# A two-layer encoder on eight cores: column sums, broadcasts, and two DVE operations of the attention loop take other places in the order of issue

## What was changed

Group 1's sum of squares is split as in groups 2 to 4 (parts 0 to 3 added by GpSimd, 4 to 7 by VectorE, then one sum of both). The squares of groups 2 to 4 are placed earlier, and `n_col` and `n_bc` of these groups stand behind gates 3 and 5 in place of 4 and 6 (`put(.., 2, ..)` and `put(.., 4, ..)`, counted from 0). GpSimd waits for `xs1_0` in place of `xs1_1` before it issues the loads of `wbg` 4 to 7. In the prologue `b_htr`, `b_ktr`, `b_h` and the statistics `b_s(17)` and `b_s(18)` move. In the loop `b_h` and `b_fin` change: `b_h` stands where `b_fin` stood, and `b_fin` stands ahead of the last `b_av` and `b_norm`.

```diff
--- before.py
+++ after.py
@@ -351,17 +351,17 @@
         if kc == 0:
             S.act(sa[:, 0:n], x, AF.Square, [xk], [sak])
             return
-        if j >= 2 and kc == 4:
+        if j and kc == 4:
             S.act(SB[:, 0:n], x, AF.Square, [xk], ['sb'])
             return
         sq, sqk = SQ[kc % 4], f'sq{kc % 4}'
         S.act(sq[:, 0:n], x, AF.Square, [xk], [sqk])
-        if j >= 2 and kc > 4:
+        if j and kc > 4:
             S.tt('dve', SB[:, 0:n], SB[:, 0:n], sq[:, 0:n], ALU.add, ['sb', sqk], ['sb'])
             if kc == 7:
                 S.tt('dve', sa[:, 0:n], sa[:, 0:n], SB[:, 0:n], ALU.add, [sak, 'sb'], [sak])
             return
-        S.tt('dve' if j < 2 else 'pool', sa[:, 0:n], sa[:, 0:n], sq[:, 0:n], ALU.add, [sak, sqk], [sak])
+        S.tt('pool' if j else 'dve', sa[:, 0:n], sa[:, 0:n], sq[:, 0:n], ALU.add, [sak, sqk], [sak])
 
     def blocks(n):
         return [(b, min(128, n - 128 * b)) for b in range((n + 127) // 128)]
@@ -441,15 +441,14 @@
         put(0, c, *sqs(1, 2 * c, 2 * c + 1))
     put(0, 3, lambda: n_col(1))
     put(0, 5, lambda: n_bc(1), *hs(1, *range(8)))
-    for c, kcs in enumerate(((0, 1, 2), (3, 4, 5), (6, 7))):
-        put(1, c, *sqs(2, *kcs))
-    put(1, 3, lambda: n_col(2))
-    put(1, 5, lambda: n_bc(2), *hs(2, *range(8)))
+    put(0, 7, *sqs(2, 0, 1, 2, 3))
+    put(1, 0, *sqs(2, 4, 5, 6, 7))
     for j in (3, 4):
-        for i, (a, b) in enumerate(((j - 2, 6), (j - 2, 7), (j - 1, 0), (j - 1, 1))):
+        for i, (a, b) in enumerate(((j - 2, 5), (j - 2, 6), (j - 2, 7), (j - 1, 0))):
             put(a, b, *sqs(j, 2 * i, 2 * i + 1))
-        put(j - 1, 3, lambda j=j: n_col(j))
-        put(j - 1, 5, lambda j=j: n_bc(j), *hs(j, *range(8)))
+    for j in (2, 3, 4):
+        put(j - 1, 2, lambda j=j: n_col(j))
+        put(j - 1, 4, lambda j=j: n_bc(j), *hs(j, *range(8)))
     for m in range(8):
         put(4, m, lambda m=m: fold(m))
     for m in range(4):
@@ -462,7 +461,7 @@
     for kc in range(8):
         n_h(0, kc)
     S.copy('dve', IDENT[:], IDF[:], ['idf'], ['ident'])
-    S.wait_all('pool', ['xs1_1'])
+    S.wait_all('pool', ['xs1_0'])
     for c in range(4, 8):
         load_wbg(c)
     load_x(2, 'wbg5')
@@ -883,25 +882,25 @@
     b_htr(2)
     b_h(3)
     out0_tile(17)
-    b_s(17)
     b_ktr(1)
     b_kv(2)
+    b_htr(3)
+    b_s(17)
     b_q(2, 0)
     b_q(2, 1)
+    b_ktr(2)
+    b_h(4)
     out0_tile(18)
-    b_s(18)
     load_late(18)
-    b_ktr(2)
-    b_htr(3)
     b_g(2, 0)
     b_qtr(2)
     b_g(2, 1)
-    b_h(4)
+    b_s(18)
     b_kv(3)
     b_q(3, 0)
+    b_htr(4)
+    b_q(3, 1)
     b_ktr(3)
-    b_q(3, 1)
-    b_htr(4)
     b_g(3, 0)
     b_qtr(3)
     b_g(3, 1)
@@ -922,14 +921,12 @@
             b_q(T2, 1)
         b_sc(Tq, 1, 0)
         b_av(Tq, 0)
-        if Tq > 3:
-            b_fin(Tq - 2)
+        if T2 + 1 <= 18:
+            b_h(T2 + 1)
         if prev:
             b_out(Tq - 1, 0)
         b_sc(Tq, 1, 2)
         b_av(Tq, 1)
-        if T2 + 1 <= 18:
-            b_h(T2 + 1)
         if kv2:
             b_ktr(T2)
         if prev:
@@ -943,6 +940,8 @@
         if own2:
             b_qtr(T2)
             b_g(T2, 1)
+        if Tq > 3:
+            b_fin(Tq - 2)
         b_av(Tq, 3)
         b_norm(Tq, 1)
     b_fin(16)
```

## The program it belongs to

```python
def reference(x, ...):
    # layer 0
    h = rms_norm(x, norm_0)
    a_u, a_v, a_gate, b_x, b_gate = split(h @ w_in_0)          # 5 x 1024 columns
    ya = spatial_gating_mixer(a_u, a_v, ...) * silu(a_gate)    # chunks of 128
    yb = multiscale_pool_mixer(b_x, ...) * silu(b_gate)        # windows 2, 4, 8, 16
    x = x + concatenate([ya, yb]) @ w_out_0
    # layer 1
    h = rms_norm(x, norm_1)
    q, k, v, gate = split(h @ w_in_1)                          # 16 heads, 4 kv heads of 64
    y = windowed_gqa(partial_rope(q), partial_rope(k), v, sink_1) * silu(gate)
    x = x + y @ w_out_1
    return rms_norm(x, final_norm)

def rms_norm(x, g):
    return x * rsqrt(mean(x * x, axis=-1) + EPS) * g
```

## Where the time went without the edit

| | |
|---|---|
| time, median of 3 runs | 839.12 us (837.49 to 839.28) |
| profiled execution, its own time | 840.99 us |
| its span, slowest core (core 2) | 838.7 us (all cores 832.9 to 838.7) |
| PE busy (TensorE products) | 771.4 us, 92% |
| DVE busy (VectorE) | 477.4 us, 57% |
| ACT busy (ScalarE) | 379.0 us, 45% |
| POOL busy (GpSimd) | 187.6 us, 22% |
| chain that ended last | PE 84%, DVE 9%, issue 3%, ACT 2%, DMA 1% |

### One profiled run, no edit

The page is one execution under the profiler, slowest core; times in us unless marked ns, Lnnn a source line. Parts: engine busy times, 40 slices in busy tenths (PEclk is TensorE's granted clock), DMA queues, the critical chain, the costliest instruction groups (busy, mean ns, idle before and its releaser), DMA issues.

```text
span 838.7 us, 14338 instructions; the slowest of 8 cores (832.9 to 838.7 us)
## 1 busy us (share of the span) xinstructions
PE 771.4 (92%) x4708; PEld 379.1 (45%) x4708; DVE 477.4 (57%) x759; ACT 379.0 (45%) x665; POOL 187.6 (22%) x284
## 2 busy tenths in 40 slices
PE   2799999999999999999999998899999998999973
PEld 1434454444445555554444443344444444444431
DVE  3545428999645555551321233567777777767763
ACT  2354245566773333330211122455665655556661
POOL 2223011113324444331212111111111111121111
PEclk9899999999999999999999999899999999999986
DMA  8935264000002654147774302000000001000011
GB/s 202 246 126 90 44 104 73 1 0 1 1 1 33 101 95 77 26 147 211 212 126 79 54 0 50 2 2 26 27 26 27 26 26 52 27 26 26 27 51 50
DMA packets 16263, 52.83 MB, mean 63 GB/s; under 512 B 2352, under 2 KB 2864, under 8 KB 16192
## 3 DMA queue, kind: packets, MB, share of 16 engines
q0 software_dynamic: 7120, 22.94, 17.0%
q1 hardware_dynamic: 9072, 28.99, 10.3%
HBM read 66.41 MB, written 8.39 MB: 89 GB/s over the span
## 4 chain that ended last, share of the span: by engine, by line
PE 84%; DVE 9%; issue 3%; ACT 2%; DMA 1%; DVEq 0%; POOL 0%; SPq 0%; ACTq 0%; POOLq 0%
PE ps L142 81%; DVE HT L168 3%; PE ps L145 3%; DVE HB L168 2%; DVE PTG L157 1%; DVE SA L157 1%; ACT ORAW L152 1%; DMA X<-xb 1%; ACT PTG L148 1%; DVE OB L168 0%; DVEq L131 0%; ACT JUNK L148 0%; DVE OB L157 0%; ACT SQ L148 0%; DVE ORAW L157 0%
## 5 line engine op out<-in xcount | busy, mean ns | idle before, releaser
L142 PE MATMUL ps<-HT,WUG 128*128 128x512 bf16 (+1 forms) x640 | 130.6, 358 | 0.0
L148 ACT ACTIVATE PTG<-ps 128x1024 bf16<-128x1024 f32 x96 | 96.1, 1025 | 22.7 <-PE ps L142 22.7
L142 PE MATMUL ps<-HT,WBG 128*128 128x512 bf16 (+1 forms) x320 | 77.8, 393 | 10.1 <-DVE HT L168 9.0
L142 PEld LDWEIGHTS ps<-HT,WUG 128*128 128x128 bf16 x640 | 61.0, 98 | 54.4
L157 DVE TENSOR_TENSOR X<-ps,X 128x512 f32<-128x512 f32 x36 | 24.8, 692 | 87.3 <-PE ps L142 64.6
L164 POOL TENSOR_SCALAR ST<-ST 128x1 f32<-128x1 f32 x52 | 15.2, 293 | 262.1 <-ACT JUNK L148 261.3
L142 PE MATMUL ps<-WO0A,YA 128*128 128x512 bf16 x288 | 68.0, 379 | 0.0
L142 PE MATMUL ps<-WO0B,YB 128*128 128x512 bf16 x288 | 68.0, 379 | 0.0
L148 ACT ACTIVATE JUNK<-X 128x1024 bf16<-128x1024 f32 x18 | 19.0, 1057 | 107.1 <-DVE X L157 107.1
L157 POOL TENSOR_TENSOR M<-M,UC 128x512 f32<-128x512 f32 (+1 forms) x40 | 46.3, 1157 | 82.2 <-DVE M L168 69.0
L142 PE MATMUL ps<-W1o,YT 128*128 128x512 bf16 x256 | 63.1, 392 | 1.4 <-DVE YT L154 1.2
(11 more groups left out here) (112 smaller groups left out, 1184.5 us busy)
## 6 DMA issues: line engine op xcount, KB each, us to landing
X<-xp SPq DMA_DIRECT2D x18, 512.0 KB, 7.6
XS<-xa SPq DMA_DIRECT2D x16, 512.0 KB, 7.0
out<-OB SPq DMA_DIRECT2D x16, 512.0 KB, 2.6
WUG<-wug POOLq DMA_DIRECT2D x8, 512.0 KB, 7.5
WBG<-wbg POOLq DMA_DIRECT2D x8, 256.0 KB, 6.3
WXT<-wxt POOLq DMA_DIRECT2D x4, 512.0 KB, 12.7
WV<-wv POOLq DMA_DIRECT2D x4, 512.0 KB, 6.0
WO0A<-wo POOLq DMA_DIRECT2D x4, 512.0 KB, 11.4
```

Source lines behind the costliest of these rows:

```text
L142: self.op('pe', lambda e: e.matmul(out, lhsT, rhs, start=start, stop=stop), reads, writes, signal)
L148: self.op('act', lambda e: e.activation(out=out, in_=in_, func=func, **kw), reads, writes)
```

## A guess before measuring

TensorE, busy 771.4 of 838.7 us, sets the end; only its idle time and lower-clock stretches can shrink. First stage 6 us, prologue 4 and loop 9 sum to 19 us: 820 us expected, within 812 to 829.

## On the chip

Run time went down by 1.7%.

The changed kernel took 824.48 us (median of 4 runs) against 838.51 us for the kernel before in the same runs: a ratio of 0.983, with a 95% interval of 0.9808 to 0.9851, or 14 us less. The forecast was 820 us, within 812 to 829. One of the four runs was slow (932.69 us, with the cores of one die at a lower granted clock); the ratio and its interval are of the other three.

The account below looks back on a forecast made before the run.

Parts of the forecast that it names:

- two terms: First stage: 5 us from one more gate in groups 2 to 4, 1.7 us by clock; 0.5 us off for group 1.
- the half microsecond: First stage, group 1: no gain, last square too late and two VectorE additions still behind it; 0.5 us off.
- The stall for the copy of K: Prologue: TensorE's 2.41 us wait for the copy of K, behind a long ScalarE square, goes; part of 4 us.
- the fallen clock behind it: Prologue: eight products after the K wait took 3.01 us in place of 1.9; this goes, part of 4 us.
- the small waits: Prologue: small waits beside the K wait go too, within the 4 us; no separate size stated.
- The wait of 1.29 us for the scaled h: Loop, 13 tiles: TensorE's wait behind the output's scaling (1.27 us on VectorE) goes; 0.6 us of new waits expected.
- its thirteenth tile: Loop: 0.7 us left as gain in each of 13 tiles, 9 us in all.
- The strongest way to a slower time: Loop: moved scaling returns whole through y's transposes, plus 0.7 us bank waits in 13 tiles; near 843 us; slower 0.03.

## Afterwards

### Why the prediction was right, and where it was not

The main cause of the 14 us is that TensorE, the engine that sets the end, stands idle for less time: 54.9 us in place of 67.6, in the mean of the six cores whose traces hold all products, while its products took nearly the same time (765.7 us in place of 767.5). By places, over the eight cores, the kernel lost 5.6 us in the first stage (on the six cores 2.2 us of idle time and 3.7 us of product time, by the clock), 4.2 us in the prologue of the attention and 9.6 us in the attention loop (both nearly all idle time), and 4.7 us came back at the end of the kernel. Each part alone made the kernel faster: the first stage alone 838.74 to 835.84 us, the prologue alone 838.74 to 834.85, the loop alone 839.08 to 833.49.

- *One more gate (eight products with the gate weights) behind the broadcast hides 1.7 us in each of the token groups 2 to 4, and the clock stays up in group 2: with 0.5 us off for group 1, 6 us.* The sum was near (5.6 us), but by luck: two terms were too small, and they nearly cancelled. The 1.7 us a group were right (17.6 to 15.9 us between two broadcasts). Group 1 lost 2.0 us before its column sum, not 0.5: with its sum split over two engines, its squares wait for GpSimd, which issues loads for 2.20 us before its first addition. With the split of group 1 undone and all else as changed, the first stage ended at 108.2 us (111.6 with it, 117.2 before) and the kernel took 820.19 us. The gates and the other earlier places thus bring about 9 us, not 6.7, and the split takes 3.4 us back. The forecast's ground for the half microsecond was the order on VectorE alone; it had not followed who gives back the buffers of the squares.
- *The stall for the copy of K and the fallen clock behind it go: 4 us.* The stall did: 4.2 us, with no wait of that kind left in the trace, and nothing lost behind it when the prologue was changed alone. The fallen clock, 1.1 us of the 4, stood on core 2 only, from which the forecast read it; on the other seven cores the gain was near 4.0 us by waits, so the small waits were worth more than the half microsecond allowed for them.
- *The wait of 1.29 us for the scaled h goes from 13 tiles, and the moved scaling of the output makes 0.6 us of new waits in each: 9 us.* The mechanism was right, and the size of the new waits nearly: a tile went from 18.80 to 18.21 us, so 0.70 us of the 1.29 came back, as a wait for the rotation (0.39 us) and one for the copy of the transposed h (0.26 us). Twelve tiles gave 6.9 us by this. That the loop came to 9.6 us is due to its first tile and the stretch ahead of it, which became 2.7 us shorter; of that the forecast had counted 0.7 us, as its thirteenth tile.
- *The sum is 19 us, 820 us.* Here the forecast fell short, by 4.5 us: it counted the moved scaling of the output by the full tiles only. From tile 15 on the next tiles have less TensorE work (no Q and gate left to project) to cover a delay of the last normalisation, and the part of the kernel behind the last transposes of h grew from 50.7 to 55.4 us: 2.7 us more idle time and 2.4 us more product time at the lower clock, on the six cores. With that scaling put back in the last three tiles alone the kernel took 820.66 us and this part 52.8 us. What is left of the growth is mostly idle time (19.9 us against 18.2), and no run shows its cause. The places are not independent either: with only the first stage changed, and no order at the end touched, this part grew to 53.2 us, with output products at the lower clock.
- *The strongest way to a slower time, that the moved scaling comes back whole and with 0.7 us more in each of 13 tiles: 843 us.* It did not happen: new waits of 0.65 us stand in a full tile against the 1.29 us that went. The 843 us do not follow from its terms either: with the wait gone and 1.27 and 0.7 us back in each tile, and the 10 us of the other two places kept, the sum is about 838 us.

What the moves in the loop are worth on their own: with the scaling of the output standing right behind that of h, in place of ahead of the last normalisation, a tile took 18.53 us and the loop 250.7 us, but the end 53.0 us, together the 303.7 us of the changed kernel (248.3 and 55.4). So the net gain of loop and end, 308.6 to 303.7 us, is the gain of scaling h earlier; moving the scaling of the output in all tiles brought nothing on balance, with 826.2 us (ratio to before 0.9836, 0.981 to 0.9862) against 824.48 (0.983, 0.9808 to 0.9851). Moved in all but the last three tiles it does gain: 820.66 us (0.9782, 0.9766 to 0.9797).

### What to carry to other kernels

When a long VectorE operation ahead of a TensorE operand is moved elsewhere in a loop, look at the last iterations by themselves: there is less work to hide it there. A move that left 0.65 us of waits in a full tile here cost 2.6 us at the end. Before splitting a chain of additions over two engines, follow the buffers as well as the data: the engine that frees the buffer may be busy issuing loads. A place of its own can then be taken out of a good change and tried alone: here undoing two small pieces, each by itself, was worth about 4 us more (the two together were not tried). And a sum that comes out right is no proof of its terms: read each place by itself, on more than one core.

### What the runs showed of the hardware

VectorE and GpSimd slowed each other. Three additions of 128x512 float32 on VectorE took 1.19, 1.39 and 0.69 us in group 1 of the changed kernel (core 5): the first two while GpSimd was adding tiles of the same size, the last when it had done. Without the split the additions of group 1 took 0.69 us. GpSimd's own additions there took 1.26 to 1.46 us, and 1.32 us with VectorE idle. At the end it goes the other way: a GpSimd operation on 128x1 elements, 0.19 us as a rule, took 1.02 us beside the output's scaling on VectorE, and the normalised y of GpSimd came behind it. The timeline of the changed kernel, core 2:

```profile
786.55 1.28 DVE L168 SCALAR_TENSOR_TENSOR OB<-OB,ST,GF 128x1024 f32<-128x1024 f32 x1
...
786.86 1.02 POOL L164 TENSOR_SCALAR ST<-ST 128x1 f32<-128x1 f32 x1 [9.14 <-ACT JUNK L148]
...
788.54 1.12 POOL L157 TENSOR_TENSOR YB<-ORAW,SG 128x512 bf16<-128x512 f32 x1
788.80 1.41 DVE L157 TENSOR_TENSOR ORAW<-ORAW,DEN 128x512 f32<-128x512 f32 x1
```

The Trainium skill, page "SBUF — State Buffer", section "Who interferes with whom", says that a VectorE instruction with two inputs in SBUF contends with a GpSimd instruction that reads SBUF. This trace agrees: all these operations read SBUF, those of VectorE from two tensors, and each is stretched only while the other engine works. With the output's scaling put back in the last three tiles the longest such GpSimd operation on core 2 took 0.19 us.

The clock made the same instructions cost differently on different cores. In the changed kernel the part behind the last transposes of h took 53.4 to 57.3 us, on eight cores with one order. Two cores whose traces hold the same 258 products there show it: on core 0 (57.3 us) TensorE was busy for 36.3 us at a mean granted clock of 0.75 of full speed, on core 3 (53.4 us) for 32.6 us at 0.79, while its idle time was nearly the same, 21.0 and 20.8 us.
